# First projection of a hybrid decoder step in two pieces: the first token tile on its own, then the other two

## Chip, cores and metric

One core of one Trainium2 chip. The time is the device time of one execution in microseconds; lower is better. A version's time is the median of its runs.

## What is computed

One inference step of a hybrid decoder trunk over 304 tokens (16 meta tokens, 256 prompt tokens, 8 sequences of 4 sample tokens) with 1024 channels. Cut to the part around the change:

```python
xp = _layer_norm(concatenate([meta, x_prompt]), ln_emb_g, ln_emb_b)   # and the same for x_sample
proj = einsum('bld,de->ble', x, w_in) + b_in                          # 1024 -> 2560 channels
q, fpre, vin, gate, u = (512 channels each)
f  = lb + (1 - lb) * sigmoid(fpre)                                    # forget gate of the HGRN2 heads
o, s_hg_new = _hgrn2_chunked(q, (1 - lb) * sigmoid(-fpre), vin, log(f), s_hg)
y, s_re_new, s_im_new = _s5_scan(u, a_re, a_im, log_dt, b_re, b_im, c_re, c_im, d, s_re, s_im)
x = _layer_norm(DN_ALPHA * x + concat(o_hg, o_ssm) @ w_out)
x = _layer_norm(DN_ALPHA * x + _peer(x, ...))                         # 16384 experts, most of the time
```

The S5 scan needs `exp(log_dt)`, `exp`, `sin` and `cos` of the state matrix and powers of it, all worked out on the chip from small inputs that do not depend on the tokens.

## The kernel before

**Tiles.** The tokens lie in three tiles, `TILES = [(0, 128), (128, 128), (256, 48)]`. They come in token-major (`x_tok`, tokens on partitions). VectorE takes mean and variance (`statistics`, L1247), ScalarE the square root (`deviation`, L1002), VectorE standardizes the tile (`standardize`, L1287) and counts `x0_ready` up. TensorE then transposes it in two halves of four 128-channel chunks (`x_transposes`, L594, jobs `("xT", t, i)`), and `embed` writes the channel-major `x_t` with the norm's gain and bias: ScalarE reads half 0 of each tile (L458), VectorE half 1 (L460).

**PSUM.** The eight banks go round over the list `JOBS`: job n uses bank n mod 8. `ps_full` counts finished jobs, `ps_read[n % 8]` finished readouts. The six `xT` jobs use banks 0 to 5, `("u", 0)` to `("u", 3)` banks 6, 7, 0, 1.

**First projections.** `project(kind)` (L620 to L628) makes four output chunks of 128 channels, each from eight accumulated products over all 304 columns of `x_t` (L626). The order on TensorE is `u`, `f`, `q`. Weights come by `load_w` (L478) into a ring of two 2 MB slots; load 2 waits until `("u", 3)` is computed. `keep_active` (L608) issues products of the identity with itself into bank 7 that nothing reads.

**Order on the other engines.** Each engine is a strict queue. ScalarE: the three `deviation`s, `embed` of half 0 of tiles 0, 1, 2, then `exp(log_dt)` (L1022), `exp` (L1024, L1026), `sin` and `cos` (L1028, L1029), and only then the readouts of `u` (L1036, L1038). VectorE: statistics and standardizing, `embed` of half 1 of the three tiles, then the small arithmetic on the state matrix from L1304, which waits for `exp(log_dt)` and ends with `abar_ready` (L1333). GpSimd: two clears, a wait for `x0_ready` 3 and the clear of `toep` (L1800), then a wait for `abar_ready`, the powers `c_cmp` (L1805 on), `c_pow` (L1814) and the rotations `rot` (L1825 to L1841), then `rot_ready` (L1842). VectorE's scan (from L1385) waits for `rot_ready`. After the scan come the products of the HGRN2 levels: VectorE makes `q_dec` (L1464), GpSimd `k_dec` (L1857), TensorE multiplies them (L704). Behind that lie the output projection (L837) and the expert part (L857, L933, L950), where TensorE has one product after the other.

Of the kernel before, what the change touches and what calls it, by code (L numbers as in the profile page):

```python
# [18 lines left out]
P = 128  # L19
D = 1024  # L20
DC = D // P
# [4 lines left out]
TILES = [(0, 128), (128, 128), (256, 48)]  # L26
# [46 lines left out]
def trunk(nc, x_prompt, x_sample, meta, state, cols_in, s5bc, rows_in, masks_in, consts_in,  # L73
# [3 lines left out]
    with ctx:  # L77
        ARENA = 16512

        def at(name, first, shape, dt=F32):  # L80

            return nc.alloc_sbuf_tensor_at(name, shape, dt, offset=ARENA + 4 * first)

        def sem(name):
            return ctx.enter_context(nc.semaphore(name))

        bank = [ctx.enter_context(nc.psum_tensor(f"bank{i}", [P, 512], F32)) for i in range(8)]
# [3 lines left out]
        x_t = at("x_t", 8192, [P, DC, NT])  # L91
# [34 lines left out]
        ident = at("ident", 39936, [P, P])  # L126
# [6 lines left out]
        cols = at("cols", 44568, [P, NCOLS])  # L133
# [131 lines left out]
        ps_full = sem("ps_full")  # L265
        ps_read = [sem(f"ps_read{i}") for i in range(8)]

        def bank_of(*name):
            return bank[J[name] % 8]

        def computed(eng, *name):

            if name[0] == "Q":
                eng.wait_ge(parts_used, 4 + 2 * (name[1] + 1))
            else:
                eng.wait_ge(ps_full, sum(other[0] != "Q" for other in JOBS[:J[name] + 1]))

        def readout(ins, *name):

            ins.then_inc(ps_read[J[name] % 8], 1)  # L280

        def evacuated(eng, *name):
            eng.wait_ge(ps_read[J[name] % 8], J[name] // 8 + 1)
# [12 lines left out]
        consts_sem = sem("consts_sem")  # L296
# [15 lines left out]
        x0_ready = sem("x0_ready")  # L312
# [115 lines left out]
        W_GROUP = {"u": 0, "f": 1, "q": 2, "v": 3, "gate": 4}  # L428
# [19 lines left out]
        def embed(op, eng, t, halves):  # L448

            t0, n = TILES[t]  # L450
            for i in halves:
                computed(eng, "xT", t, i)
                for k in range(4):
                    c = 4 * i + k
                    dst, src = x_t[:, c, t0:t0 + n], bank_of("xT", t, i)[:, k * n:(k + 1) * n]
                    g, b = emb_g[:, c:c + 1], emb_b[:, c:c + 1]
                    if eng is nc.scalar:
                        last = op(dst, src, ACT.Identity, scale=g, bias=b)  # L458
                    else:
                        last = op(dst, src, g, b, ALU.mult, ALU.add)  # L460
                readout(last, "xT", t, i)
# [118 lines left out]
        def _(pe):  # L580
# [7 lines left out]
            mm = nc.tensor.matmul  # L588

            def transposes(name, srcs):  # L590

                b = begin(*name)
                for k, (src, n) in enumerate(srcs):
                    last = nc.tensor.transpose(b[:, k * n:(k + 1) * n], src, ident[:n, :n])  # L594
                last.then_inc(ps_full, 1)

            def x_transposes(kind, t, halves=(0, 1)):
                t0, n = TILES[t]
                for i in halves:
                    transposes((kind, t, i), [(x_tok[:n, t, (4 * i + c) * P:(4 * i + c + 1) * P], n)  # L600
                                              for c in range(4)])
# [3 lines left out]
            def keep_active(b, moving, n):  # L605

                for _ in range(n):
                    mm(b, ident[:, :], moving, start=True, stop=True)  # L608

            for t in range(3):  # L610
                keep_active(bank[7][:, 0:P], ident[:, :], (5, 2, 2)[t])
                pe.wait_ge(x0_ready, t + 1)
                x_transposes("xT", t)
            keep_active(bank[7][:, 0:P], ident[:, :], 6)

            def weights(n):
                pe.wait_ge(w_loaded[n % 2], 16 * (n // 2 + 1))
                return w_ring[:, n % 2, :, :]

            def project(kind):  # L620

                w = weights(W_GROUP[kind])
                for m in range(4):
                    b = begin(kind, m)
                    for c in range(DC):
                        last = mm(b[:, 0:NT], w[:, c, m * P:(m + 1) * P], x_t[:, c, :],  # L626
                                  start=c == 0, stop=c == DC - 1)
                    last.then_inc(ps_full, 1)  # L628

            def project_tok(kind, t):  # L630

# [14 lines left out]
                        if c == DC - 1:  # L646
                            last.then_inc(ps_full, 1)

            for t in range(3):
                for i in range(2):  # L650
                    evacuated(pe, "xT", t, i)
            project("u")
            project("f")
            project("q")

# [8 lines left out]
            for b4 in range(4):  # L664
                b = begin("toep", b4)
                for k in range(4):
                    pair = 4 * b4 + k
                    for i in range(SC):
                        for r in range(2):
                            last = mm(b[32 * i:32 * i + 32, k * P + 32 * i:(k + 1) * P],  # L670
                                      w1f[:, r * NPAIR + pair, 96:128], cpf[:, r, pair, 0:P - 32 * i],
                                      start=r == 0, stop=r == 1, tile_position=(0, 32 * i))
# [8 lines left out]
            for b6 in range(6):  # L681
                b = begin("X", b6)
                units = range(6 * b6, min(6 * b6 + 6, 32))
                for k, un in enumerate(units):
                    last = mm(b[:, k * NCH:(k + 1) * NCH], w1tf[:, un, :], u4[:, un % NPAIR, :],
                              start=True, stop=True)
# [48 lines left out]
            for t, (t0, n) in enumerate(TILES):  # L735
                pe.wait_ge(k_decayed, tiles_before(P) + t + 1)
                b = begin("kend", t)
                for hd in range(HEADS):
                    last = nc.tensor.transpose(b[:n, hd * P:(hd + 1) * P], k_dec[:, hd, t0:t0 + n], ident[:, :])
# [21 lines left out]
            for t, (t0, n) in enumerate(TILES[:2]):  # L761
                b = begin("o", t)
# [3 lines left out]
                for hd in range(HEADS):  # L766
                    o = b[:n, hd * P:(hd + 1) * P]
                    last = mm(o, att[:n, t, hd, 0:n], v_tok[:n, t, hd * P:(hd + 1) * P], start=True, stop=t == 0)
                    if t == 1:
                        last = mm(o, q_dec[:, hd, t0:t0 + n], s_prompt[:, hd, :], start=False, stop=True)  # L770
# [4 lines left out]
            b, n = begin("o", 2), TILES[2][1]  # L775
# [14 lines left out]
            for c in range(2):  # L790
# [4 lines left out]
                last = sample_outputs(c, 0)  # L795
# [11 lines left out]
            for m in range(4):  # L807
                b = begin("glu", m)
                for c in range(4):
                    last = mm(b[:, 0:NT], wglu[:, c, m * P:(m + 1) * P],  # L810
                              z_t[:, c, :, :].rearrange("p j n -> p (j n)"), start=c == 0, stop=c == 3)
# [10 lines left out]
            for k, t in enumerate(MIX_ORDER):  # L822
# [9 lines left out]
                else:  # L832
                    for i in range(2):
                        w = weights(5 + i)
                        b = begin("mix", t, i)
                        for c in range(DC):
                            last = mm(b[:n, :], src[c], w[:, c, :], start=c == 0, stop=c == DC - 1)  # L837
# [77 lines left out]
            for t, (t0, n) in enumerate(PTILES[:2]):  # L915
                pe.wait_ge(idx_ready, t + 1)
                for a in range(3):
                    last = nc.tensor.transpose(bank[4 + t][:, a * n:(a + 1) * n], idx_f[:n, t, a, :], ident[:n, :n])
# [7 lines left out]
            with pe.Fori(0, GROUPS // 4, 1) as i:  # L926
                for s in range(4):
# [4 lines left out]
                    for u in range(4):  # L932
                        last = mm(bank[6 + turn][:, u * P:(u + 1) * P], hot1[:, turn, u, :], hot_g[:, turn, u, :],  # L933
                                  start=True, stop=True)
# [28 lines left out]
            for half in range(2):  # L963
                last = mm(bank[0][NG * half:NG * half + NG, :], sel_s[:, :], acc_s[:, half * 512:(half + 1) * 512],
                          start=True, stop=True, tile_position=(0, NG * half))
# [277 lines left out]
        def _(dve):  # L1243
            link = chain(dve, dch)
            V = dve
# [35 lines left out]
            def standardize(t):  # L1281

                n = TILES[t][1]
                x = x_tok[:n, t, :]
                dve.wait_ge(ln_std, t + 1)
                link(V.reciprocal(rstd[:n, 3 + t:4 + t], rstd[:n, 3 + t:4 + t]))
                V.tensor_scalar(x, x, mv[:n, 2 * t:2 * t + 1], rstd[:n, 3 + t:4 + t], ALU.subtract,  # L1287
                                ALU.mult).then_inc(x0_ready, 1)

            V.memset(rms[:, :], 1.0).then_inc(ones_ready, 1)  # L1290
            for t in range(3):
                dve.wait_ge(x_in[t], 16 if t == 1 else 32)
                statistics(x_tok[:TILES[t][1], t, :], t, TILES[t][1])
                if t > 0:
                    standardize(t - 1)
            standardize(2)
            dve.wait_ge(consts_sem, 48)
            for t in range(3):
                embed(V.tensor_scalar, dve, t, (1,))


            dve.wait_ge(cols_sem, 32)
# [45 lines left out]
            for g in range(2):  # L1348
                h = slice(64 * g, 64 * g + 64)
                last = V.tensor_copy(w1[h, :, :, :, g, :].rearrange("p r a j c -> p (r a) j c"),  # L1350
                                     w1c[h, :, :, :, :].rearrange("p r a j c -> p (r a) j c"))
# [37 lines left out]
            for r in range(2):  # L1389
                gf = G[r].rearrange("p a n -> p (a n)")  # L1390
                last = V.tensor_tensor_scan(gf, df, gf, 0.0, ALU.mult, ALU.add)
# [6 lines left out]
            for r in range(2):  # L1398
                last = V.tensor_tensor(fins[:, r, :, 0:NB], fins[:, r, :, 0:NB], X[r][:, :, 0:NB], ALU.add)
# [93 lines left out]
            for t in (1, 2):  # L1493
# [4 lines left out]
                for hd in range(HEADS):  # L1498
                    last = V.scalar_tensor_tensor(s_prompt[:, hd, :], s_prompt[:, hd, :],
                                                  pre[:, hd, last_col:last_col + 1],  # L1500
                                                  bank_of("S", t)[:, hd * P:(hd + 1) * P], ALU.mult, ALU.add)
# [62 lines left out]
            for k, t in enumerate(MIX_ORDER):  # L1564
                n = TILES[t][1]
                x = x_tok[:n, t, :]
                for i in range(2):
# [6 lines left out]
                    last = V.bn_stats(stats[:n, 12 * t + 6 * i:12 * t + 6 * i + 6], xx)  # L1574
# [199 lines left out]
            for t in range(2):  # L1774
                x = x_res[:, t, :]
                for i in range(2):
# [5 lines left out]
                    last = V.bn_stats(stats[:, 12 * t + 6 * i:12 * t + 6 * i + 6], xx)  # L1782
# [209 lines left out]
```

## Time and profile before

| | us |
|---|---|
| median of 3 runs | 1072.67 (1072.67 to 1073.79) |
| the profiled execution | 1075.2 |
| its span, first to last instruction | 1073.4 |
| TensorE busy in it | 1050.3 |
| VectorE busy | 851.1 |
| ScalarE busy | 517.9 |
| GpSimd busy | 577.7 |

The profiled execution lasts 1.8 us longer than its span; the rest lies ahead of the first and behind the last instruction. Matmuls overlap each other, so that a busy TensorE is not one at its peak. A float32 matmul stands in the profile as two records, a transpose as one. An idle engine costs time only where it is the one that the end waits for.

### The profile page before, as it was taken

What the parts mean: (1) busy time and instruction counts of PE and PEld (TensorE: products, weight loads), DVE (VectorE), ACT (ScalarE), POOL (GpSimd) and SP (SyncE); (2) the same over time, 40 slices, a digit from 0 to 9 for tenths busy, and PEclk for the clock granted to TensorE, in tenths of its full rate; (3) what the DMA queues carried; (4) which work ended last, traced back from release to release, by engine and by line L of the source; (5) the groups of instructions that cost most, each with busy time, mean ns of one, the idle gap of its engine ahead of it and who ended that gap; (6) DMA issues with size and microseconds to landing.
All of it is one profiled execution on the core that took longest, in us unless ns stands there. A gap on an engine that the chain in (4) does not pass through costs nothing.

```text
span 1073.4 us, 21200 instructions
## 1 busy us (share of the span) xinstructions
PE 1050.3 (98%) x6896; PEld 917.8 (86%) x6896; DVE 851.1 (79%) x1997; ACT 517.9 (48%) x1101; POOL 577.7 (54%) x543
## 2 busy tenths in 40 slices
PE   6999989999999999999999999999999999999997
PEld 5785685479999999999999999998888888888785
DVE  6917888627999999599999999736777777777767
ACT  4250135125555555654554444455555555555553
POOL 5992431136789999999999999780111111110000
PEclk9999999999999999999999999999999999999999
DMA  7430734254445555566666666567977777775552
GB/s 269 121 140 1 235 97 139 79 176 138 138 157 185 187 179 183 205 233 203 213 211 216 204 207 215 168 203 283 342 254 247 272 252 252 262 260 195 180 194 102
DMA packets 73791, 209.32 MB, mean 195 GB/s; under 512 B 11072, under 2 KB 20416, under 8 KB 73616
## 3 DMA queue, kind: packets, MB, share of 16 engines
q1 hardware_dynamic: 64096, 175.06, 47.2%
q0 software_dynamic: 9216, 33.56, 11.0%
q8 instruction: 20, 0.33, 0.1%
q10 hardware_dynamic: 432, 0.14, 0.1%
q14 instruction: 27, 0.22, 0.1%
HBM read 202.23 MB, written 4.73 MB: 193 GB/s over the span
## 4 chain that ended last, share of the span: by engine, by line
PE 87%; POOL 6%; DVE 4%; ACT 1%; issue 1%; DMA 1%; DVEq 0%; SPq 0%; POOLq 0%
PE bank L857 39%; PE bank L950 31%; PE bank L933 5%; PE bank L837 3%; PE bank L878 1%; PE bank L977 1%; PE bank L704 1%; PE bank L810 1%; PE bank L802 1%; PE bank L723 1%; PE bank L644 1%; PE bank L636 1%; POOL c_pow L1814 1%; DMA x_tok<-in_x_prompt 1%; PE bank L594 1%
## 5 line engine op out<-in xcount | busy, mean ns | idle before, releaser
L1010 ACT ACTIVATE parts<-raw 128x512 fp32r<-128x512 f32 x532 | 335.6, 632 | 372.5 <-PE bank L857 234.7
L1876 POOL TENSOR_TENSOR parts<-raw,parts 128x512 fp32r<-128x512 f32 x292 | 387.5, 1345 | 101.1 <-ACT parts L1010 94.4
L857 PE MATMUL bank<-xw,parts 128*128 128x256 f32 (+1 forms) x3456 | 435.5, 286 | 1.0 <-issue 1.0
L857 PEld LDWEIGHTS bank<-xw,parts 128*128 128x128 f32 x3456 | 422.3, 190 | 2.2 <-issue 2.2
L950 PE MATMUL bank<-parts,w_hi 128*128 128x512 f32 x992 | 305.4, 389 | 0.0
L1753 DVE TENSOR_TENSOR parts<-raw,parts 128x512 fp32r<-128x512 f32 x248 | 168.3, 691 | 86.6 <-ACT parts L1010 83.5
L950 PEld LDWEIGHTS bank<-parts,w_hi 128*128 128x128 f32 x992 | 186.0, 188 | 39.2 <-DVE parts L1753 0.8
L950 PE MATMUL bank<-parts,w_lo 128*128 128x512 f32 x496 | 193.0, 389 | 0.0
L1911 POOL DMA_INDIRECT v_got<-in_blocks,row_u x32 | 35.6, 1114 | 206.0 <-DVE acc_s L1746 190.1
L950 PEld LDWEIGHTS bank<-parts,w_lo 128*128 128x128 f32 x496 | 93.1, 188 | 19.5
L1684 DVE TENSOR_SCALAR hot_g<-bank,idx_t 128x128 f32<-128x128 f32 x256 | 101.9, 398 | 0.0
L1683 DVE TENSOR_SCALAR hot<-bank,idx_t 128x128 f32<-128x128 f32 x256 | 86.7, 339 | 0.0
L933 PE MATMUL bank<-hot_g,hot 128*128 128x128 f32 x512 | 67.5, 275 | 0.0
L933 PEld LDWEIGHTS bank<-hot_g,hot 128*128 128x128 f32 x512 | 62.5, 191 | 0.0
L1917 POOL TENSOR_TENSOR x_res<-x_res,rows_ln 128x1024 f32<-128x1024 f32 x1 | 2.3, 2344 | 105.6 <-ACT x_res L1238 105.6
L1883 POOL DMA_INDIRECT u_got<-in_u_rows,row_u x32 | 55.1, 1722 | 4.9 <-issue 2.0
L1729 DVE TENSOR_TENSOR w_lo<-store,w_hi 128x256 fp32r<-128x256 f32 x126 | 53.8, 428 | 0.0
L626 PE MATMUL bank<-x_t,w_ring 128*128 128x304 f32 x192 | 49.4, 419 | 0.7 <-DVE x_t L460 0.7
L1210 ACT ACTIVATE w_hi<-store 128x256 fp32r x120 | 48.3, 402 | 0.0
L626 PEld LDWEIGHTS bank<-x_t,w_ring 128*128 128x128 f32 x192 | 36.4, 190 | 13.4 <-issue 0.9
L1708 DVE CUSTOM_DVE_ANT_0 u_got<-u_got,x_samples 128x1024 f32<-128x1024 f32 x32 | 45.9, 1434 | 0.3 <-DMA u_got<-in_u_rows,row_u 0.3
L1691 DVE TENSOR_TENSOR store<-store,bank 128x256 f32<-128x256 f32 (+32 forms) x72 | 21.4, 298 | 25.2 <-ACT bank L1188 24.6
(329 smaller groups left out, 1070.0 us busy)
## 6 DMA issues: line engine op xcount, KB each, us to landing
raw<-in_blocks SPq DMA_DIRECT2D x272, 512.0 KB, 3.4
w_ring<-in_w_in SPq DMA_DIRECT2D x5, 2048.0 KB, 9.2
w_ring<-in_w_out SPq DMA_DIRECT2D x2, 2048.0 KB, 8.0
s_samp<-in_state SPq DMA_DIRECT2D x8, 256.0 KB, 5.6
rows_ln<-in_rows SPq DMA_DIRECT2D x4, 512.0 KB, 6.3
out_hg_sample<-s_samp SPq DMA_DIRECT2D x8, 256.0 KB, 3.6
wglu<-in_w_glu SPq DMA_DIRECT2D x1, 1024.0 KB, 5.0
rows_emb<-in_rows SPq DMA_DIRECT2D x2, 512.0 KB, 4.7
```

Of the source, the lines that this page charges most:

```text
L626: last = mm(b[:, 0:NT], w[:, c, m * P:(m + 1) * P], x_t[:, c, :], start=c == 0, stop=c == DC - 1)
L857: last = mm(b[:, 0:cols], w[:, a, :], xw[:, x, c, 0:cols], start=(c == 0 and (a, x) == (0, 0)), stop=(c == DC - 1 and a == 1))
L933: last = mm(bank[6 + turn][:, u * P:(u + 1) * P], hot1[:, turn, u, :], hot_g[:, turn, u, :], start=True, stop=True)
L950: last = mm(bank[4 + 2 * t + half][:, :], w[:, s, t * P:(t + 1) * P], parts[:, 2 * s + half, a, :], start=first and k == 0, stop=False, sk ...
L1010: A(parts[:, q % 4, 0, :], raw[:, (s + 2) % 4, (q % 2) * 512:(q % 2 + 1) * 512], ACT.Copy).then_inc(hi_ready, 1)
L1210: A(w_hi[:, s % 2, :], store[:, bass.ds(4 * i + s, 1), :].squeeze(1), ACT.Copy).then_inc(whi_ready, 1)
L1683: V.tensor_scalar(hot1[:, g % 2, u, :], iota_ps, idx_t[:, 0, n:n + 1], None, ALU.is_equal)
L1684: last = V.tensor_scalar(hot_g[:, g % 2, u, :], iota_ps, idx_t[:, 1, n:n + 1], idx_t[:, 2, n:n + 1], ALU.is_equal, ALU.mult)
L1729: V.tensor_tensor(v_weights(b, 1), store[:, b, :], v_weights(b, 0).bitcast(F32), ALU.subtract).then_inc(wlo_ready, 1)
L1753: V.tensor_tensor(v_parts(n, half, 1), raw[:, (n + 2) % 4, half * 512:half * 512 + 512], v_parts(n, half, 0).bitcast(F32), ALU.subtract).t ...
L1876: G.tensor_tensor(parts[:, q % 4, 1, :], raw[:, (q // 2 + 2) % 4, (q % 2) * 512:(q % 2 + 1) * 512], parts[:, q % 4, 0, :].bitcast(F32), AL ...
L1883: G.indirect_dma_start(u_got[k % 3][:, :], None, u_rows, bass.IndirectOffsetOnAxis(ap=row_u[:, 0, k:k + 1], axis=0)).then_inc(u_row[k % 3] ...
```

## The change

TensorE transposes tiles 0 and 1 as before. Then it runs the products of the first two `u` chunks over the 128 columns of tile 0, waits for the third tile to be standardized, transposes it, runs the other two `u` chunks over tile 0, and then all four chunks over the 176 columns of tiles 1 and 2. The waits for the readouts of the transposes stand in the first chunk of each piece. Of the 15 `keep_active` products (5, 2 and 2 ahead of the transposes of the three tiles, 6 behind them) the 2 ahead of tile 2 and the 6 behind it are gone. VectorE reads out its half of tile 0 ahead of standardizing tile 2.

```diff
--- before.py
+++ after.py
@@ -607,11 +607,12 @@
                 for _ in range(n):
                     mm(b, ident[:, :], moving, start=True, stop=True)
 
-            for t in range(3):
-                keep_active(bank[7][:, 0:P], ident[:, :], (5, 2, 2)[t])
-                pe.wait_ge(x0_ready, t + 1)
-                x_transposes("xT", t)
-            keep_active(bank[7][:, 0:P], ident[:, :], 6)
+            keep_active(bank[7][:, 0:P], ident[:, :], 5)
+            pe.wait_ge(x0_ready, 1)
+            x_transposes("xT", 0)
+            keep_active(bank[7][:, 0:P], ident[:, :], 2)
+            pe.wait_ge(x0_ready, 2)
+            x_transposes("xT", 1)
 
             def weights(n):
                 pe.wait_ge(w_loaded[n % 2], 16 * (n // 2 + 1))
@@ -627,6 +628,21 @@
                                   start=c == 0, stop=c == DC - 1)
                     last.then_inc(ps_full, 1)
 
+            def project_u(tiles, ms):
+
+                cols = slice(TILES[tiles[0]][0], sum(TILES[tiles[-1]]))
+                w = weights(W_GROUP["u"])
+                for m in ms:
+                    b = begin("u", m) if 0 in tiles else bank_of("u", m)
+                    for c in range(DC):
+                        if m == 0 and c % 4 == 0:
+                            for t in tiles:
+                                evacuated(pe, "xT", t, c // 4)
+                        last = mm(b[:, cols], w[:, c, m * P:(m + 1) * P], x_t[:, c, cols],
+                                  start=c == 0, stop=c == DC - 1)
+                    if 2 in tiles:
+                        last.then_inc(ps_full, 1)
+
             def project_tok(kind, t):
 
                 w = weights(W_GROUP[kind])
@@ -646,10 +662,11 @@
                         if c == DC - 1:
                             last.then_inc(ps_full, 1)
 
-            for t in range(3):
-                for i in range(2):
-                    evacuated(pe, "xT", t, i)
-            project("u")
+            project_u((0,), range(2))
+            pe.wait_ge(x0_ready, 3)
+            x_transposes("xT", 2)
+            project_u((0,), range(2, 4))
+            project_u((1, 2), range(4))
             project("f")
             project("q")
 
@@ -1293,10 +1310,11 @@
                 statistics(x_tok[:TILES[t][1], t, :], t, TILES[t][1])
                 if t > 0:
                     standardize(t - 1)
+            dve.wait_ge(consts_sem, 48)
+            embed(V.tensor_scalar, dve, 0, (1,))
             standardize(2)
-            dve.wait_ge(consts_sem, 48)
-            for t in range(3):
-                embed(V.tensor_scalar, dve, t, (1,))
+            embed(V.tensor_scalar, dve, 1, (1,))
+            embed(V.tensor_scalar, dve, 2, (1,))
 
 
             dve.wait_ge(cols_sem, 32)
```

## Rows read from the trace of the kernel before

**Rows 1.** Page, part 1: busy us of each engine, share of the span, instructions.

```profile
PE 1050.3 (98%) x6896; PEld 917.8 (86%) x6896; DVE 851.1 (79%) x1997; ACT 517.9 (48%) x1101; POOL 577.7 (54%) x543
```

**Rows 2.** Chain that ended last, to 250 us: start us, us, what ran.

```profile
13.85 2.64 ACT x_t L458 x8
...
16.51 1.28 ACT L1022
...
22.83 0.36 POOL c_cmp L1805
...
87.61 1.29 DVE cm_scan L1385
...
113.29 3.89 POOL k_dec L1857 x2
...
190.67 8.76 PE bank L837 x16
...
214.86 6.88 PE bank L837 x16
...
245.70 2.77 PE bank L878 x24
```

**Rows 3.** Waits, 17 to 240 us: who for whom, us in total, times, longest.

```profile
DVE cm_scan L1385 <- POOLq L1842: 30.0, 1, 30.0
```

**Rows 4.** Timeline of TensorE, 6 to 34 us: start us, us, line, operation.

```profile
7.20 2.50 PE L608 MATMUL bank<-ident 128*128 128x128 f32 x10 [7.20 <-DMA iota<-in_consts]
...
13.05 1.20 PE L594 MATMUL bank<-ident,x_tok 128*128 128x128 f32 x8
14.09 0.61 PE L608 MATMUL bank<-ident 128*128 128x128 f32 x4
14.63 0.69 PE L594 MATMUL bank<-ident,x_tok 48*128 48x48 f32 x8
15.25 1.60 PE L608 MATMUL bank<-ident 128*128 128x128 f32 x12
17.56 16.61 PE L626 MATMUL bank<-x_t,w_ring 128*128 128x304 f32 x64 [0.70 <-DVE x_t L460]
```

**Rows 5.** Timeline of ScalarE and VectorE, 12 to 18 us.

```profile
12.13 1.48 ACT L458 ACTIVATE x_t<-bank,lane 128x128 f32<-128x128 f32 x4
...
12.10 0.81 DVE L1287 TENSOR_SCALAR x_tok<-x_tok,small 128x1024 f32<-128x1024 f32 x1
...
13.01 0.80 DVE L1287 TENSOR_SCALAR x_tok<-x_tok,small 48x1024 f32<-48x1024 f32 x1
13.73 3.57 DVE L460 TENSOR_SCALAR x_t<-bank,lane 128x128 f32<-128x128 f32 x12
```

**Rows 6.** First load of w_ring, issued at 3.14 us: us to landing.

```profile
DMA to landing us min/median/max: 10.5/10.5/10.5
```

**Rows 7.** Page, part 5: busy us, mean ns of one record.

```profile
L626 PE MATMUL bank<-x_t,w_ring 128*128 128x304 f32 x192 | 49.4, 419 | 0.7 <-DVE x_t L460 0.7
...
L933 PE MATMUL bank<-hot_g,hot 128*128 128x128 f32 x512 | 67.5, 275 | 0.0
```

**Rows 8.** Timeline of TensorE and VectorE, 114 to 119 us.

```profile
115.44 1.05 PE L704 MATMUL bank<-q_dec,k_dec 128*128 128x128 f32 x8
117.31 1.62 PE L704 MATMUL bank<-q_dec,k_dec 128*128 128x128 f32 x16 [0.82 <-POOL k_dec L1857]
...
114.49 1.55 DVE L1464 TENSOR_TENSOR q_dec<-q_t,pre 128x512 f32<-128x512 f32 x3
```

**Rows 9.** Stretches: busy us (records) by engine, granted clock, DMA share, GB/s.

```profile
225.00:228.40 3.40, 1.91 (x12) 1.31 (x12) 2.65 (x5) 1.20 (x2) 0.00 (x0) 1.00 0.53 169
228.40:231.60 3.20, 3.20 (x16) 3.20 (x15) 0.12 (x1) 0.63 (x1) 0.00 (x0) 0.50 0.90 284
...
1066.00:1068.00 2.00, 0.00 (x0) 0.00 (x0) 1.90 (x5) 0.20 (x1) 1.83 (x1) 1.00 0.00 0
1068.00:1070.00 2.00, 0.00 (x0) 0.00 (x0) 1.93 (x4) 0.00 (x0) 0.00 (x0) 0.52 0.64 262
```

## The prediction

> **What bounds the kernel now.** I began with the busy shares [rows 1]. TensorE is busy in 98% of the span, so the first guess is that an earlier start of its products is worth its full length. That share is a mean over stages, and the chain that ended last [rows 2] corrects it for the stage of the change. From 13.85 us the chain runs over ScalarE's readouts of the transposes and its table load for `exp(log_dt)` at 16.51, and on VectorE's small arithmetic to GpSimd's `c_cmp` at 22.83. GpSimd then works on powers and rotations until VectorE's scan starts at 87.61, and the scan leads to `k_dec` at 113.29. The `u` products are nowhere on it. The waits say how firmly: VectorE stood 30.0 us until GpSimd's `rot_ready` [rows 3]. TensorE comes back into the chain at 117.31, after 0.82 us of waiting for `k_dec` [rows 8], and from there nearly everything is products.
>
> So two paths meet near 117 us and are nearly equally long: TensorE's own queue, and ScalarE, VectorE, GpSimd and VectorE again. The second ends last, by 0.8 us. The timelines of the first 34 us [rows 4, 5] then give the pieces.
>
> **The change, TensorE's side.** Before, the 64 records of `u` run from 17.56 to 34.0 (64 times 49.4/192 = 0.257 us is 16.5) [rows 4, 7]. Now the products of tile 0 can start when tile 1's transposes are issued. The next instruction behind them stood at 14.09 [rows 4]; I take 14.15. Their inputs are there: ScalarE's half of tile 0 ends at 13.61 and the first weights land at 3.14 + 10.5 = 13.64 [rows 5, 6], the latter with only 0.5 us to spare. VectorE finishes tile 1's standardizing at 12.91 and now reads out its half of tile 0 next: 12 such readouts took 3.57 us, so four take 1.2 to 1.3 and end near 14.3, ahead of the fifth product, near 15.1. The third tile is then standardized from about 14.4 to 15.2 (0.80, plus the reciprocal), against 13.81 before; GpSimd's clear of `toep` follows it by the same 1.4 us and is over long before 22.83, where GpSimd is next wanted. All of that is hidden under the first tile-0 products.
>
> The first piece is 2 chunks of 8 products, 32 records of 128 columns. No record in the trace has exactly this form, so I bound it. By columns alone one takes 0.257 x 128/304 = 0.108 us [rows 7]. The slowest steady stream of 128-column records with new weights is L933, 67.5/512 = 0.132 [rows 7]; the key products, 128 columns too, take 2.77/24 = 0.115 [rows 2]. I take 0.115, since it also switches weights each time: 3.7 us, with 3.45 and 4.2 as ends. The third tile's transposes thus start at 17.85 instead of 14.63, and this is the step on which everything hangs.
>
> The Trainium skill ("TensorE: Matmul & The Clock Gate", Back-to-back issue gap) has a rule against this split: with a weight load for every matmul, 128 columns cost about 81 ns of spacing and not the 56 ns of streaming alone. As an estimate from that page, the same ratio on 0.108 us would give 0.156 us a record, 5.0 us for the piece, and a total slip 1.3 us larger than the one below. The two streams named above show less than that, so the sum goes by them.
>
> The rest of TensorE's piece: transposes to 18.5 (0.69), 32 more records to 22.2, and 64 records of 176 columns at 0.257 x 176/304 = 0.149, 9.5 us, to 31.7. TensorE is then 34.0 - 31.7 = 2.3 us ahead of before. The eight `keep_active` products removed (16 of the records in rows 4) had filled waiting time and cost nothing; `u` work fills that time now. Load 2 of the weights waits for the last `u` chunk and so moves 2.3 us forward; the moves of `u` between partitions behind it on the DMA queue do the same. Nobody was late for them.
>
> **The change, the path that ends last.** ScalarE's readouts of half 0 of tile 2 stand in its queue ahead of `exp(log_dt)`, and so do VectorE's of half 1 ahead of L1304. Both now wait for transposes that stand behind 16 products. Before, ScalarE ended them at 13.85 + 2.64 = 16.49 [rows 2]. Now: transposes start 17.85; the first half is readable 0.55 later (for tile 1 it was 0.80 from 13.05 to 13.85, at 128 columns; eight 48-column records together took 0.69) [rows 2, 4]; four readouts of 48 columns take 2.64 - 1.48 = 1.16 to 1.32 (half of 2.64), I take 1.2 [rows 2, 5]. That is 19.6, a slip of 3.1 us. VectorE's four (some 1.0 us) end near 19.8, ahead of the `exp` at 21.1, and add nothing. Behind ScalarE's slip are queued the two tables, `exp`, `sin`, `cos`; for them wait L1304 to L1333 on VectorE; for `abar_ready` waits GpSimd, whose chain has hardly a gap until 87.6; for `rot_ready` waits VectorE's scan. Nothing on the way has slack: a chain of waits on each other moves as a block. Ends of the slip: 2.8 (0.108 a record) to 3.9 (0.132, and a start 0.3 later, as 0.26 us passed between the readout and 17.56 before).
>
> TensorE's gain of 2.3 us is worth nothing, since it waits at the meeting point anyway. There it arrives at 115.44 - 2.3 = 113.1. `q_dec` of tile 0, ready near 115.0 before (a third of 1.55 after 114.49) [rows 8], is ready at 118.1. The 16 further records need `k_dec`, from 117.2 before to 120.3 now [rows 2, 8]. TensorE idles 5 us, works 0.9 and idles 1.4.
>
> **The clock.** I found no idle time of this length between 20 us and the last product. Shorter holes already brought the granted clock down: from 225.0 to 228.4 TensorE was busy 1.91 of 3.40 us, and the clock stood at 0.50, that is 1.2 GHz, in the following 3.20 us [rows 9]. At the end of the kernel, with TensorE silent after the last product, it was still 1.00 until 1068 and 0.52 after it [rows 9]. So I expect it at the lower level when the products resume. Price: 16 records of L837 took 8.76 us over such a dip and 6.88 without, 1.9 us [rows 2]. Here part is covered, as the 0.9 us of work at 118.1 run inside the wait for `k_dec`; if all of the slow 3.2 us counts from 118.1 only 1.0 lies behind 120.3 and costs about 0.5, if it counts from 120.3 the whole 1.9 is paid. I take 1.3, near the middle.
>
> By the same page of the Trainium skill (What's actually happening), the array's clock falls to 1.2 GHz when the engine has been idle and returns only after sustained work; the rows of the two dips agree, 0.50 and 0.52.
>
> **Sum.** 3.1 + 1.3 = 4.4 us later. The profiled execution, 1075.2 (span 1073.4), would be 1079.6. It lies 2.5 above the median of the runs, so on that scale the forecast is 1072.67 + 4.4 = 1077.1, slower by 0.41%.
>
> **Rivals.**
> 1. *The slip without the clock* (0.32): TensorE idles but the clock holds, or this dip takes the place of a later one (there were two, after 190 and 228 us). Then 3.1 only: 1075.8. For it: over 225.0 to 228.4 itself, holes included, the clock read 1.00, so the fall comes late and a hole may escape it; against it: this hole of 5 us is longer than all of the idle time of that stretch, 1.5 us [rows 9].
> 2. *TensorE is the bound after all* (0.05): this is the one on the other side. If the wait at `rot_ready` were not what holds the scan, the 2.3 us of `u` would arrive at the end: 1070.4. It decides if ScalarE's `exp` does not slip, that is if the transposes of tile 2 start no later than 14.63. With 3.45 us of products ahead of them they cannot by these rows; even without a slip only the 0.8 us of wait at 117.31 could be won, 1071.9.
> 3. *The slip is covered* (0.08, within 0.2%): a slip under 2.1 us. It asks for products at 0.08 us a record, or for a gap in GpSimd's chain; the rows have neither.
> 4. *The early products run slowly* (0.06): at 7.20, ten records of the same size took 2.50 us, twice as long as later ones [rows 4], and the weights have only 0.5 us of margin. At that pace the piece takes 32 x 0.25 = 8 us, 4.3 more: 1081.4 with the clock loss, 1080.1 without.
>
> The forecast itself has 0.44, and 0.05 remains for other slower outcomes.
>
> **Range.** The forecast's own range is 1076.0 to 1078.5 (2.8 + 0.5 to 3.9 + 1.9). Rival 1 reaches down to 1072.67 + 2.8 = 1075.5. With 0.2 for scatter and an extra 0.5 for a second changed dip the range is 1075.3 to 1079.0, which leaves out rivals 2, 3 and 4. About 0.2% is what a measurement of this kernel can tell from no change. Faster 0.05, same 0.08, slower 0.87.
>
> **What the profile after would show.** The step of the slip: L594 for 48 columns starts near 17.9 and L1022's table load near 19.6. Its passing on: GpSimd's first `c_cmp` near 25.9 and the scan near 90.7, both 3.1 later, with VectorE's wait for L1842 still about 30. TensorE's lead: the last `u` chunk done near 31.7. The meeting: an idle time of some 5 us on TensorE before the `k_dec` products, and a granted clock of 0.5 in a stretch of about 3 us after it. What would prove me wrong: ScalarE's table load still near 16.5, a GpSimd chain shorter than before, or a chain that runs over `u` products.

## The result, and the profile after

The changed kernel takes 1077.8 us (median of 7 runs, 1075.73 to 1079.29) against 1072.67 (7 runs, 1071.47 to 1073.79): ratio 1.0047, 95% interval 1.0036 to 1.0057, slower by half a per cent, with 1 outside the interval. Measured twice more in other groups of runs it came to 1.0034 (1.0021 to 1.0046) and 1.0048 (1.0032 to 1.0063). The mean over all 23 runs of it is 1077.8, and that over the 81 runs of before in the three later groups 1073.3 (1073.2 with the first seven); 1073.3 is used below.

The page of the changed kernel shows nothing of this, as before [rows 1] TensorE is busy 98% of the span:

```profile
PE 1049.4 (98%) x6944; PEld 921.7 (86%) x6944; DVE 850.9 (79%) x1997; ACT 517.9 (48%) x1101; POOL 578.4 (54%) x543
```

The chain that ended last, up to 135 us (start, duration, what ran), answers to [rows 2]:

```profile
9.76 1.97 PE bank L594 x8
...
12.58 1.71 PE bank L594 x8
14.29 4.07 PE bank L641 x32
18.36 0.39 PE bank L594 x4
18.78 1.24 ACT x_t L458 x4
20.04 1.28 ACT L1039
...
26.36 0.36 POOL c_cmp L1823
...
91.23 1.29 DVE cm_scan L1403
...
118.18 0.61 DVE q_dec L1482
118.88 2.05 PE bank L721 x8
120.93 2.85 PE bank L721 x16
123.78 7.41 PE bank L652 x16
131.19 2.27 PE bank L721 x24
```

The tile-0 products (L641) have come into the chain, between two transposes, and everything behind them is late: ScalarE's table load for `exp(log_dt)` at 20.04 instead of 16.51, `c_cmp` at 26.36 instead of 22.83, the scan at 91.23 instead of 87.61. GpSimd's chain itself has the same length, 64.9 and 64.8 us. The tokens came 0.68 us earlier in this execution (tile 0's transposes at 9.76 and not 10.44), so relative to them the slip is 4.3 us. In two more profiles of the changed kernel it is 3.4 and 3.1.

The timeline of TensorE at the meeting point, beside [rows 8]:

```profile
107.55 7.13 PE L652 MATMUL bank<-w_ring,x_t 128*128 128x512 f32 x16
118.88 4.90 PE L721 MATMUL bank<-q_dec,k_dec 128*128 128x128 f32 x24 [4.20 <-DVE q_dec L1482]
```

These are the products of tile 0 with the gate weights (L652; L636 before) and then the `q_dec` products. Between them TensorE is idle for 4.20 us, where before it was not idle ahead of tile 0's `q_dec` products and 0.82 us ahead of the others. The stretches of this kernel (busy us and records by engine, then granted clock, DMA share, GB/s), beside [rows 9]:

```profile
114.70:117.80 3.10, 0.00 (x0) 0.00 (x0) 3.03 (x5) 0.00 (x0) 3.10 (x3) 0.97 0.87 250
117.80:120.90 3.10, 2.02 (x8) 1.78 (x8) 3.07 (x6) 0.63 (x1) 3.10 (x3) 0.50 1.07 285
120.90:124.30 3.40, 3.40 (x18) 3.00 (x18) 3.16 (x7) 0.48 (x1) 2.42 (x3) 0.50 0.54 130
...
190.90:194.30 3.40, 3.40 (x13) 1.17 (x8) 1.92 (x3) 0.15 (x1) 0.00 (x0) 1.00 0.11 34
...
228.40:231.60 3.20, 1.71 (x10) 1.03 (x10) 2.45 (x5) 1.20 (x2) 0.00 (x0) 1.00 0.50 168
```

After the hole the clock stands at 0.50, 1.2 GHz, until about 124. The 16 records behind `k_dec` take 2.85 us instead of 1.62, the gate's 16 take 7.41 instead of 7.06. At 131.19 the kernel is 5.2 us behind before, which had this row at 126.00.

The spans of the two profiled executions, 1075.4 and 1073.4, differ by 2.0 only, because that of before had two later falls of the clock, after 190 and after 228 us [rows 2, 9], and this one has none there. The first of them reads, in before,

```profile
190.90:194.30 3.40, 3.40 (x5) 1.35 (x4) 3.30 (x5) 0.00 (x0) 0.00 (x0) 0.50 0.00 0
```

The changed kernel is still 5.2 us behind where the products of the output projection begin (195.85 against 190.67), and 2.0 behind at 247.66 (245.70 before). In between it has two groups of records in less time: 16 of the output projection in 7.06 instead of 8.76 us, and 120 of the expert part in 16.22 instead of 17.74. Where the clock falls changes from one execution to the next. So the stretch up to 131 us tells what the change does, and the medians tell the size.

### The profile page after: what moved, and what is told of

Read it like the earlier page. It is cut to its first block, busy times and chain, and to the rows that moved or that the text cites. A ratio compares the mean times of both kernels' runs of the same rounds, so it can differ in the third digit from the quotient of the medians.

```text
span 1075.4 us, 21297 instructions
## 1 busy us (share of the span) xinstructions
PE 1049.4 (98%) x6944; PEld 921.7 (86%) x6944; DVE 850.9 (79%) x1997; ACT 517.9 (48%) x1101; POOL 578.4 (54%) x543
## 4 chain that ended last, share of the span: by engine, by line
PE 88%; POOL 6%; DVE 4%; issue 1%; ACT 1%; DMA 0%; DVEq 0%; SPq 0%; POOLq 0%
PE bank L874 39%; PE bank L967 31%; PE bank L950 5%; PE bank L854 3%; PE bank L721 1%; PE bank L895 1%; PE bank L994 1%; PE bank L827 1%; PE bank L594 1%; PE bank L819 1%; PE bank L652 1%; PE bank L740 1%; PE bank L660 1%; POOL c_pow L1832 1%; POOL pool_tmp L394 1%
## 5 line engine op out<-in xcount | busy, mean ns | idle before, releaser
L1764 DVE SCALAR_TENSOR_TENSOR acc_s<-v_got,c_s,acc_s 128x1024 f32<-128x1024 f32 x31 | 39.6, 1278 | 0.0
L1720 DVE TENSOR_TENSOR store<-store,bank 128x224 f32<-128x224 f32 (+31 forms) x64 | 32.6, 510 | 1.6 <-ACT store L1210 1.0
```

## Experiments

Each kernel ran beside before on the same chip. "Changed" is the changed kernel.

**Tile 2's transposes first.** Of the change only this is undone:

```diff
-            project_u((0,), range(2))
             pe.wait_ge(x0_ready, 3)
             x_transposes("xT", 2)
-            project_u((0,), range(2, 4))
+            project_u((0,), range(4))
             project_u((1, 2), range(4))
```

> The changed kernel, but TensorE transposes tile 2 ahead of all u products; the u products stay split (tile 0, then tiles 1 and 2) and VectorE's order stays changed. Theory (the loss is the slip of exp(log_dt) behind 16 products, plus the clock fall that it brings on): ScalarE's table load for exp comes back to about 0.7 us after where it was, since VectorE standardizes tile 2 only 0.7 to 1.4 us later than before; no idle time above 2 us on TensorE near 117, no clock fall there; the time is that of the kernel before plus 0 to 1 us (1072.7 to 1073.7). Rival (the split itself, 48 more records and their weight loads, costs the time): still 3 us or more slower than before. Rival (TensorE is the bound): 1 to 2 us faster than before, as TensorE still ends u about 2 us earlier.

1073.44 us, ratio 0.9995 (0.9986 to 1.0005). The split with its 64 more records (48 more in all, as 16 of `keep_active` are gone), and VectorE's order, are still in it, and the loss is gone. Its chain:

```profile
11.41 1.97 PE bank L594 x8
...
15.13 2.70 ACT x_t L458 x8
17.85 1.28 ACT L1038
...
88.99 1.29 DVE cm_scan L1402
...
118.69 1.62 PE bank L720 x16
120.31 7.07 PE bank L652 x16
```

From tile 0's transposes to the table load it takes 6.44 us, against 6.07 before and 10.28 in the changed kernel; the products behind `k_dec` run at full speed again. So the place of tile 2's transposes is the cause. The profiles show it as a fixed distance: from the start of tile 2's transposes to the scan it takes 72.8 to 73.0 us in before (14.63 to 87.61), here (16.11 to 88.99), and in seven more, those of the changed kernel (18.29 to 91.23 in the first) and of its versions that leave ScalarE's order as it is. TensorE ends `u` 1.4 us earlier after tile 0's transposes than in before (22.1 against 23.6 us) and wins nothing by it, which also tells against TensorE as the bound.

**VectorE's order back.** TensorE's order stays changed:

```diff
-            embed(V.tensor_scalar, dve, 0, (1,))
             standardize(2)
+            embed(V.tensor_scalar, dve, 0, (1,))
             embed(V.tensor_scalar, dve, 1, (1,))
```

> The changed kernel with VectorE's order of before (tile 2 standardized ahead of all readouts); TensorE's order stays changed. Theory (the slip comes from the 16 products ahead of tile 2's transposes, VectorE's order is hidden under them): TensorE still starts tile 2's transposes after the products, ScalarE's exp is as late, the time equals the changed kernel's within 0.5 us. VectorE's half of tile 0 ends about 1.3 us later, near the fifth product, and may hold it for up to 0.5 us. Rival (VectorE's reordering caused a good part): 1 us or more faster than the changed kernel.

1.0044 (1.0029 to 1.0060), the changed kernel's time. The part of the change on VectorE is worth nothing that could be measured, in either direction. In its profile the hole on TensorE is 4.32 us, and the scan starts 80.42 us after tile 0's transposes, 3.2 more than in before. One row of it could be misread, the wait at the scan:

```profile
DVE cm_scan L1403 <- PE bank L652: 30.0, 1, 30.0
```

Read so, the chain of this execution, and that of one of the filled kernel below, runs over TensorE and the `u` products, which the prediction named as a sign against it. But the program has no wait of the scan for the L652 products; they only happened to end, at 91.29, just ahead of it. What it does wait for is ScalarE's readout of X, done at 84.7, and `rot_ready`: GpSimd's last rotation ended at 90.96 and the scan started 0.38 us behind it, as in before (87.23 and 87.61).

**One chunk ahead instead of two.** Half the dose:

```diff
-            project_u((0,), range(2))
+            project_u((0,), range(1))
             pe.wait_ge(x0_ready, 3)
             x_transposes("xT", 2)
-            project_u((0,), range(2, 4))
+            project_u((0,), range(1, 4))
```

> The changed kernel with 8 instead of 16 products ahead of tile 2's transposes (one u chunk). Theory (slip follows the products put ahead, and the clock falls if the hole before the q_dec products is long): slip against before about 1.3 to 1.8 us instead of 3.6, hole on TensorE 2 to 2.7 us instead of 4.2; 1.3 to 1.8 us slower than before without a clock fall, up to 3 with it. Rival (the split costs, not the place of tile 2): as the changed kernel, about 5. Rival (nothing under 2 us arrives at the end): same as before.

1.0031 (1.0015 to 1.0048), 3.3 us. Timeline of ScalarE and TensorE:

```profile
18.86 1.28 ACT L1039 ACT_TABLE_LOAD   x1
...
117.62 1.13 PE L721 MATMUL bank<-q_dec,k_dec 128*128 128x128 f32 x8 [2.09 <-DVE q_dec L1482]
```

Tile 0's transposes began at 11.16, so the table load comes 7.70 after them, a slip of 1.6, as expected, and the hole is 2.09. The cost is twice the slip, a little above the 3 us that were expected at most, in the middle of a wide interval (1.6 to 5.2 us). In the profiled execution the clock did not fall there, and it took 1075.49, 1.7 above the median of before in its group (1073.77); single executions scatter by more than that, so this is no measurement of the slip's price. The mean clock over its 8 runs was 0.9950, against 0.9963 for before beside it. More falls in the other runs would fit that, but no profile shows where they were. The slip is shown here; what it costs at half the dose is not settled.

**The slip without the split.** The kernel before, with two unused activations ahead of `exp`:

```diff
+            xf = x_tok[:, 0:2, :].rearrange("p t d -> p (t d)")
+            A(du[:, :, :].rearrange("p a n -> p (a n)"), xf[:, 0:1216], ACT.Identity)
+            A(att[:, :, :, :].rearrange("p t h s -> p (t h s)"), xf[:, 0:1536], ACT.Identity)
             act.wait_ge(cols_sem, 32)
             A(dt_, col("ldt"), ACT.Exp).then_inc(dt_ready, 1)
```

> The kernel before, untouched on TensorE, with two activations of 1216 and 1536 elements (results not used) ahead of exp(log_dt) on ScalarE: some 3.0 us, from 0.49 us for 304 elements. It makes the slip without any split and without TensorE's lead. Theory: GpSimd's chain, the scan and the k_dec products come 3.0 us later; the hole on TensorE is 3.0 to 3.8 us; 3.0 us slower than before if the clock holds, 3.5 to 4.9 if it falls. Rival (the split and its records matter, the slip alone is absorbed): under 1 us slower.

1.0036 (1.0021 to 1.0051), 3.9 us. Its timelines:

```profile
16.54 1.25 ACT L1022 ACTIVATE du<-x_tok 128x1216 f32<-128x1216 f32 x1
17.64 1.52 ACT L1023 ACTIVATE att<-x_tok 128x1536 f32<-128x1536 f32 x1
19.16 1.28 ACT L1025 ACT_TABLE_LOAD   x1
...
119.96 2.85 PE L704 MATMUL bank<-q_dec,k_dec 128*128 128x128 f32 x16 [0.92 <-POOL k_dec L1860]
122.74 8.63 PE L636 MATMUL bank<-w_ring,x_t 128*128 128x512 f32 x16
```

The two activations take 2.6 us ahead of the table load (16.54 to 19.16), and nothing else is changed. Measured from tile 0's transposes (10.90 here), the load comes 8.26 us after them instead of 6.07 and the scan, at 90.26, 79.36 us after them instead of 77.17: a slip of 2.2, less than the 3.0 that was meant. All of the changed kernel's symptoms appear: a hole of 2.1 us, the clock at 0.50 from 120.9 to 124.3, the records behind `k_dec` at 2.85 us for 1.62, the gate at 8.63 for 7.13. A slip of 2.2 us on ScalarE, an engine that is busy 48% of the span, costs the kernel 3.9 (2.3 to 5.5 by the interval).

**The hole filled.** The changed kernel with the slip left in; 16 products of the identity with itself, which nothing reads, run ahead of the gate products of tile 0, so that these end near the `q_dec` products and not 4.2 us ahead of them:

```diff
+                        if k == 0:
+                            keep_active(begin("gate", 0)[:, 0:P], ident[:, :], 16)
                         project_tok("gate", k)
```

> The changed kernel with 16 products of the identity with itself (128 columns, nothing reads them) ahead of the gate products of tile 0, to fill 3.9 us of TensorE's idle time before the products that wait for q_dec. The slip of 3.6 us is left in. Theory (slip 3.1 to 3.6 plus 1.3 to 1.9 of lower clock): the clock stays at 1.00 through 116 to 125 us, the products behind k_dec take 1.6 instead of 2.85 us, and the time falls by 1.2 to 1.9 us against the changed kernel, to about 1076. Rival (the clock costs nothing here, all is slip): same time as the changed kernel, 1077.8. Rival (TensorE is the bound): 3.9 us slower.

1.0029 (1.0016 to 1.0042). The stretches of this kernel:

```profile
114.70:117.80 3.10, 3.10 (x9) 1.31 (x7) 3.03 (x5) 0.00 (x0) 3.10 (x3) 1.00 0.78 225
117.80:120.90 3.10, 1.61 (x11) 1.00 (x9) 3.07 (x7) 0.63 (x1) 3.10 (x3) 1.00 1.03 279
120.90:124.30 3.40, 3.40 (x21) 2.27 (x22) 3.17 (x7) 0.52 (x1) 2.42 (x3) 1.00 0.65 157
```

The clock stays at 1.00, and the 16 records behind `k_dec` take 1.62 us again. As the intervals of the two kernels overlapped, both were measured once more in one group.

> The changed kernel once more, beside the others of this group, to have its ratio from the same chip and with more runs. Expected: 1.0047 again, within 1.0036 to 1.0057.

> The changed kernel a third time, as the partner of the filled one in the same group. Expected: 1.003 to 1.005 of before; mean clock over its runs 0.9943, as in its 17 runs so far.

> The changed kernel with the hole filled by 16 products, again, now beside the changed kernel. If the clock fall at 118 us costs 1 us or more: ratio below the changed kernel's by 0.001 to 0.002, mean clock near that of before (0.9966). If it costs nothing: the same ratio as the changed kernel.

Changed 1.0034 in one group, just under the interval expected for it, and 1.0048 (1.0032 to 1.0063) in this; filled 1.0024 (1.0014 to 1.0033) beside it, 0.0024 less, where 0.001 to 0.002 were expected. Over all 23 runs each, the means are 1077.8 and 1076.2, and the mean granted clocks 0.9943 and 0.9967, the latter that of before (0.9966). So the clock is worth 1.6 us over all runs (0.7 to 2.5 by their scatter, and 2.6 in the group run together). What remains with it gone is 2.9 (1076.2 less 1073.3), about the size of the slip.

**The arithmetic in the gap.** In the changed kernel ScalarE and VectorE wait more than 3 us for tile 2's transposes (3.79 and 3.33 in its profile). This version puts `exp`, `sin`, `cos` and the arithmetic there:

```diff
-            for t in range(3):
+            for t in range(2):
                 embed(A, act, t, (0,))
...
             A(cs, absr, ACT.Sin).then_inc(sin_ready, 1)
+            embed(A, act, 2, (0,))
...
-            embed(V.tensor_scalar, dve, 2, (1,))
...
             V.tensor_tensor(ai, mag, sn, ALU.mult).then_inc(abar_ready, 1)
+            embed(V.tensor_scalar, dve, 2, (1,))
```

> The changed kernel, but exp, sin and cos on ScalarE and the arithmetic up to abar_ready on VectorE stand ahead of the readouts of tile 2, in the gap in which both engines wait for the transposes; TensorE's queue is untouched. Theory (exp(log_dt) behind the readouts is the whole slip): exp's table load near 15 us, abar_ready near 21 instead of 26, GpSimd's chain and the scan about 5 us earlier than in the changed kernel and 1 to 1.5 us earlier than before; TensorE's lead of 2 us is then of use up to that point: 1071 to 1072, 1 to 1.5 us faster than before. If cols land late (14.1 us before) up to 0.5 of it is lost. Rival (something else in the split delays the end): no faster than the changed kernel by more than 2 us. Rival (TensorE is the bound): 1070.6 or less.

> The version with exp, sin, cos and their arithmetic in the gap, again, to see whether it is faster than before beyond noise: its first ratio was 0.9983, 0.9971 to 0.9994. Expected 0.998 to 0.999 from an abar_ready that is 1.5 us earlier relative to the arrival of the tokens.

0.9983 (0.9971 to 0.9994), and the second time 0.9994 (0.9982 to 1.0007). Its chain in the first:

```profile
15.57 1.28 ACT L1039
...
21.90 0.35 POOL c_cmp L1824
...
86.51 1.29 DVE cm_scan L1404
...
116.21 1.62 PE bank L721 x16
117.83 7.06 PE bank L652 x16
```

With tile 0's transposes at 10.83, the scan starts 75.68 us after them, against 77.17 before and 81.47 in the changed kernel. That is 1.5 us better than before, as expected; in the second profile it is 1.1 (76.09). The means of its 24 runs and the 81 of before are 1072.1 and 1073.3. It repairs the whole loss; whether it beats before is not settled, since only one of the two intervals excludes 1, and the second ratio lies above the 0.998 to 0.999 expected.

**The same order without the split.** The kernel before with this order on ScalarE and VectorE, in the same four places:

> The kernel before (u in one piece) with the same new order on ScalarE and VectorE: readouts of tile 2 only after sin, cos and abar_ready. It asks whether the split is needed for that gain. Theory (two paths of nearly equal length meet near 117 us): GpSimd's chain starts 1.2 us earlier than before, but u waits for tile 2's readouts until about 22.5 instead of 17.6, so that TensorE's path becomes the longer one by 4 to 5 us less its 0.8: 3.5 to 4.5 us slower than before, and a cold start of u (idle from 17 to 22.5) may add 1 to 2. Rival (only ScalarE's path counts): 1 us faster than before.

1.0054 (1.0039 to 1.0068), 5.8 us. Its waits (who for whom, us in total, times, longest), beside [rows 3]:

```profile
DVE cm_scan L1387 <- ACT x_s L1070: 31.5, 1, 31.5
...
PE bank L626 <- DVE x_t L460: 6.0, 1, 6.0
```

Now the scan no longer waits for GpSimd but for products that TensorE made late, after a wait of 6.0 us ahead of `u` and a start at the lower clock (granted 0.50 from 22 to 28 us). The scan starts at 94.47, 83.07 us after tile 0's transposes. Both paths count: the split keeps TensorE fed while the arithmetic goes ahead.

**TensorE later, in the kernel before.** `keep_active(bank[7][:, 0:P], ident[:, :], 16)` instead of 6 ahead of `u`.

> The kernel before with 16 instead of 6 products of the identity ahead of u: TensorE's u, f and q come some 1.3 to 2.0 us later (10 products of 0.24 us, of which 0.7 fall into its wait for the readouts), nothing else moves. Theory (two paths meet near 117 us, TensorE's is 0.8 us the shorter): the time rises by the delay less 0.8 us, 0.5 to 1.2 us, 1073.2 to 1073.9. Rival (TensorE is the bound from the start): the whole delay, 1.3 to 2.0 us. Rival (the other path has several us of lead): nothing.

0.9996 (0.9987 to 1.0005): no loss could be measured, where 0.5 to 1.2 us were expected. `u` started at 18.77 instead of 17.56, and the timeline of VectorE reads

```profile
87.72 1.29 DVE L1385 TENSOR_TENSOR cm_scan<-x_s,rot 128x1088 f32<-128x1088 f32 x1 [30.22 <-ACT x_s L1069]
```

TensorE's path, over ScalarE's readout of X, is now the one that ends last at the scan, if by 0.11 us only, and from there on it stays the longer one. This is the chain:

```profile
117.27 2.27 PE bank L704 x24
119.55 7.07 PE bank L636 x16
126.61 2.27 PE bank L704 x24
```

The 1.2 us at `u` have become 1.7 at the gate products (110.14 against 108.47), as a wait among the `toep` products grew from 0.25 to 0.82 us. At 126.61 TensorE is 0.6 us behind before (126.00), with tile 0's transposes at the same time (10.43 and 10.44). So the slack there was about 1.1 us, and the profile shows a loss of the size that was expected. That the times do not show it has a likely reason in the clock: its mean over these 11 runs was 0.9978, against 0.9968 for before beside it, and by the line given at the end of this document 0.001 is worth 0.6 us. This is an estimate and not a test.

## Why the prediction was right

The forecast was 1077.1, slower by 0.41%, and 1077.8 was measured. The mechanism is the one forecast. That the sum comes so close is partly luck: the slip was 3.1 to 4.3 us and the price of the clock 0.5 to 1.6 us in single profiles, against 3.1 and 1.3 in the sum. Its steps:

- *Two paths, and TensorE's is not the one that ends last.* Right: delaying ScalarE alone costs 3.9 us, moving its arithmetic forward repairs the loss, and earlier `u` products alone bring nothing.
- *The slip.* Right in place, 3.1 forecast and 4.3, 3.4 and 3.1 in the three profiles of the changed kernel, in the order in which they were taken. The first is large for two reasons. Tile 1's transposes took 1.91 us against 1.20 [rows 4], which puts the products 0.7 us later (4.32 us after tile 0's transposes, 3.65 before); I had taken their speed from one execution. And from the first of the 32 records to tile 2's transposes it took 4.21 us (14.08 to 18.29), 0.132 a record, my upper bound. In the other two profiles it took 3.66 and 3.77, 0.114 and 0.118, near the 0.115 of the sum. The ratio on the page "TensorE: Matmul & The Clock Gate" (Back-to-back issue gap) of the Trainium skill, which would have given 5.0 us by my estimate, was not reached in any.
- *VectorE's part is hidden.* Right, with its order put back the time is the same.
- *TensorE's lead is wasted.* Right that it is worth nothing, wrong in size. `u` was done at about 32.1 instead of 34.0, 1.9 us ahead and not 2.3. Of that 0.9 was left at the gate products (end 114.7 against 115.6): a wait of 1.2 us among the `toep` products (L687), 0.25 before, took the rest. The profile names no releaser for it, and it stays open. The hole was 4.2 us instead of 5 for this reason.
- *The clock.* Right, and shown by filling the hole: 1.6 by the means of the runs, 1.3 in the sum. By the records it was 1.6 us in the profile above (2.85 for 1.62 and 7.41 for 7.06) but only 0.5 in the third of the changed kernel (2.16 for 1.62), where the clock was back earlier (0.93 over 120.9 to 124.3). The second wait, forecast at 1.4 us ahead of the `k_dec` products, did not show in the first profile, as the 8 records ahead of it took 2.05 us at the low clock. Rival 1, the slip alone, is what the filled kernel shows, 2.9 us.
- *The profiled execution.* Forecast 1079.6, but it took 1077.17. The falls of the clock later in the kernel were taken as fixed; they are not.

Rival 2, TensorE as the bound, is excluded by the version with tile 2's transposes first, and rival 3, a covered slip, by the scan, which came 3.1 to 4.3 us later. Rival 4, slow early products, did not happen at half speed, but the slow transposes of tile 1 are a weak form of it. Why they were slow is not shown: the granted clock reads 1.00 from 12 to 15 us in the profiles of both kernels.

## What to carry to other kernels

Before starting one engine's work earlier, look at what is pushed behind it in that engine's queue, and follow who reads that: here 16 products ahead of eight short transposes held up a tiny `exp` on an engine with a busy share of 48%, and 65 us of GpSimd's chain hung on it. A busy share of 98% does not say that an engine sets the end in a given stage; two paths within some 1 us of each other have to be moved together. And a hole on TensorE can cost more than the delay that makes it, when the clock is low as work resumes; filling it with unused products took back 1.6 of 4.5 us.

## What the runs showed of the hardware

The time of one kernel scatters by some 5 us (before, 35 runs beside each other: 1070.8 to 1075.9), more than the change is worth. Two sources can be read. The tokens arrive at different times: VectorE's first statistics began at 5.03 to 6.62 us in the profiles. And the granted clock falls at different places: the mean clock of single runs of before went from 0.994 to 0.999, and a line through the 81 times gives 0.6 us for each 0.001. After the hole of 4.2 to 4.3 us the clock fell to 0.50 in all four profiles that have it unfilled. After a hole of 2.1 us, with 0.92 more ahead of the `k_dec` products, it fell in one profile (the delayed `exp`) and not in another (one chunk ahead), so such a hole is neither safe nor certain to cost.
